# The router stage of a two-layer trunk, rearranged by token tile, with fewer unread matmuls

## The chip, the cores and the metric

The kernel runs on one NeuronCore of one Trainium2 chip. The metric is the device time of an execution in microseconds (us). TensorE is called PE, VectorE DVE, ScalarE ACT, GpSimd POOL and the engine that issues most of the loads SP, as in the profile.

## The reference

The reference is a trunk of two residual layers over 256 tokens of 1024 features, in float32. Both layers mix tokens through gated branches, and then attend to 256 memory tokens. Layer 0 ends in a dense SwiGLU. Layer 1, which matters here, ends in a mixture of eight experts:

```python
x = x + _memory_cross_attention(...)
h = _rms_norm(x, norm_ffn_g[l])
...
def _moe_swiglu(h, router, w_gu, w_down):
    logits = (t @ router).astype(jnp.float32)
    top_val, top_idx = lax.top_k(logits, TOP_K)        # 2 of 8
    w = jax.nn.softmax(top_val, axis=-1)
    combine = jnp.einsum('tk,tke->te', w, one_hot(top_idx))
    for e in range(N_EXPERTS):
        y = y + combine[:, e:e + 1] * _swiglu(t, w_gu[e], w_down[e])
```

## The kernel before, in words

The 256 tokens are two token tiles (`tt` 0 and 1) of 128. Every large product is made in float32 accuracy from rounded parts: ACT rounds an operand to its high part (`w_hi`, `hT_hi`, `eT_hi`), DVE subtracts it from the operand for the rest (`w_lo`, ...), and PE makes three matmuls, high by high, low by high and high by low (`product`, lines 587 to 589). Weights arrive in slots of 512 KB through a ring, 14 slots long in the experts' stage; SP refills a slot when DVE has counted up `lo_ready` for it. `split_to` and `e_split_to` on ACT (line 1203, 1221) and on DVE (1618, 1630) are these splits. The order of work on every engine is written out by hand, and the engines meet only in semaphores.

The change is in the stage between layer 1's cross-attention and its experts. The order there is:

- PE makes the attention's output projection in four parts: half `nb` (0 or 1) of the features, tile `tt`, the halves in banks `G` and `T`. DVE adds each part to the residual `xs` (line 1986, semaphore `xo_added`). Ahead of each of the two adds of half 1 DVE does two splits of expert weights (`e_split_to(0, E_SKIP + 2 + 2 * tt)`).
- PE transposes `xs` with `turn`: features of half 0 while the projection runs, half 1 when all four adds are done. A bank holds two blocks of features for both tiles. ACT scales the transposed blocks by the gains into `hT_f32` (`whole_turned`, line 1494, semaphore `rhT`).
- ACT squares `xs` (`half_squares`, line 1503) and takes the root; DVE forms the normalised tokens `xn` (line 2023); ACT rounds them to `xn_hi` (line 1514). The rest, `xn_lo`, is made by POOL for tile 0 (line 548) and by DVE for tile 1 (line 2050).
- PE makes the router's logits (line 1033) from `hT_f32` as plain float32 matmuls of 8 columns, half 0 of the features, then half 1.
- `keep_warm` (line 637) issues 512-column matmuls whose result nobody reads: 5 ahead of the second half of the logits, 13 behind the logits, and 4 behind the counts.
- DVE picks the two largest logits (lines 2028 to 2045, semaphore `picked`). PE counts tokens by expert (lines 1039 to 1043). DVE makes positions and the first selection (`select`), and PE gathers the first expert's tokens with it (`gather_first`, line 1059: 32 passes of 128 columns over `xn_hi` and `xn_lo`).
- ACT and DVE split the gathered rows (lines 1523, 2069), and PE begins expert 0 (`item(0, first=True)`). From there on the experts' products follow each other to the end.

Of the kernel before, what the change touches and what calls it, by code (L numbers as in the profile page):

```python
# [28 lines left out]
F32 = mybir.dt.float32  # L29
F32R = mybir.dt.float32r  # L30
I32 = mybir.dt.int32
ALU = mybir.AluOpType
ACT = mybir.ActivationFunctionType
AX = mybir.AxisListType

P = 128
D = 1024
SEQ = 256
TT = SEQ // P
KT = D // P  # L40
DEPTH = 2
# [8 lines left out]
NE = 8  # L50
# [18 lines left out]
E_ALL, E_SKIP = 70, 6  # L69
# [46 lines left out]
G_XA, G_FFN, G_MEM = 0, 16, 32  # L116
# [11 lines left out]
def trunk(nc, consts, x, mem, positions, norm_mix_g, w_in, conv_w, conv_b, conv_ln_g, conv_ln_b, pool_w,  # L128
# [3 lines left out]
    with ctx:  # L132
# [14 lines left out]
        xs = sb("xs", [P, TT, D])  # L147
        xn = sb("xn", [P, TT, D])
# [4 lines left out]
        with ExitStack() as s:  # L153
            hT_f32 = sb("hT_f32", [P, KT, SEQ], F32, s)
# [28 lines left out]
        gcol = sb("gcol", [P, G_ROWS])  # L183
# [10 lines left out]
        half_ssq = sb("half_ssq", [P, 2, TT])  # L194
        srt = sb("srt", [P, 4 * DEPTH, TT])
        rs = sb("rs", [P, 4 * DEPTH, TT])
        rt = sb("rt", [P, KT, NE])
# [91 lines left out]
        def S(name):  # L289
            if name not in names:  # L290
                names[name] = sem(name)
            return names[name]
# [207 lines left out]
        def _(pool):  # L500
# [43 lines left out]

            pool.wait_ge(S("mergedT"), 4 * DEPTH)
            pool.dma_start(merged[:, 0, :], norm_ffn_g[DEPTH - 1:DEPTH, :].to_broadcast([P, D])).then_inc(S("grow_in"), 16)
            pool.wait_ge(S("xn_hi"), 1)
            pool.tensor_tensor(xn_lo[:, 0, :], xn[:, 0, :], xn_hi[:, 0, :].bitcast(F32), ALU.subtract).then_inc(S("xn_lo0"), 1)

            pool.wait_ge(S("xn"), TT)  # L550
            pool.wait_ge(S("zeroed"), 16 * 4 * NE)
# [32 lines left out]
        def _(pe):  # L584
# [9 lines left out]
            def e_have(i, m):  # L594
                pe.wait_ge(lo_ready, e_count(i, m))
# [23 lines left out]
            def turn(src, banks, done):  # L619

                for b in banks:
                    for kt in (2 * b, 2 * b + 1):
                        for tt in range(TT):
                            mm = pe.transpose(TB[b][:, (kt % 2) * 256 + tt * P:(kt % 2) * 256 + tt * P + P],  # L624
                                              src[:, tt, kt * P:kt * P + P], ident)
                    mm.then_inc(done, 1)
# [6 lines left out]
            def keep_warm(bank, times):  # L633


                for _ in range(times):
                    pe.matmul(bank[:], w_hi[2][:, 0:P], w_hi[2][:, 0:512], start=True, stop=True)  # L637
# [382 lines left out]
                down(NF - 1)  # L1020


            for half_k in range(2):
                if half_k:
                    pe.wait_ge(S("xo_added"), 4 * DEPTH)
                    turn(xs, (2, 3), S("xT"))
                if half_k:
                    e_have(0, E_SKIP)
                    keep_warm(T[0], 5)
                pe.wait_ge(S("rhT"), 2 * half_k + 2)  # L1030
                for tt in range(TT):
                    for k in range(4 * half_k, 4 * half_k + 4):
                        mm = pe.matmul(G[tt][:, 0:NE], hT_f32[:, k, tt * P:tt * P + P], rt[:, k, :],
                                       start=(k == 0), stop=(k == KT - 1))
            mm.then_inc(S("logits"), 1)
            keep_warm(T[0], 13)
            pe.wait_ge(S("picked"), 1)

            pe.matmul(T[1][:, 0:NE], tri_lt, lg[:, 6, 0, :], start=True, stop=True)
# [143 lines left out]
        def _(act_e):  # L1183
# [304 lines left out]
            def whole_turned(banks):  # L1488

                for b in banks:  # L1490
                    act_e.wait_ge(S("xT"), 12 * (DEPTH - 1) + 8 + b + 1)
                    for kt in (2 * b, 2 * b + 1):
                        g = G_FFN + KT * (DEPTH - 1) + kt
                        ins = nc.scalar.activation(hT_f32[:, kt, :], TB[b][:, (kt % 2) * SEQ:(kt % 2) * SEQ + SEQ],
                                                   ACT.Copy, scale=gcol[:, g:g + 1])
                    ins.then_inc(S("rhT"), 1)

            def half_squares(nb):

                act_e.wait_ge(S("xo_added"), 4 * (DEPTH - 1) + 2 * nb + 2)  # L1500
                for tt in range(TT):
                    sl = slice(nb * 512, nb * 512 + 512)
                    nc.scalar.activation(xn[:, tt, sl], xs[:, tt, sl], ACT.Square,
                                         accum_out=half_ssq[:, nb, tt:tt + 1]).then_inc(S("squares"), 1)

            half_squares(0)
            whole_turned((0, 1))
            half_squares(1)
            act_e.wait_ge(S("squares_added"), 1)
            token_root(DEPTH - 1, FFN)  # L1510
            whole_turned((2, 3))
            for tt in range(TT):
                act_e.wait_ge(S("xn"), tt + 1)
                nc.scalar.activation(xn_hi[:, tt, :], xn[:, tt, :], ACT.Copy).then_inc(S("xn_hi"), 1)
# [84 lines left out]
        def _(dve):  # L1599
# [24 lines left out]
            def e_split_to(i, m_end):  # L1624

                while e_nxt[0] < m_end:
                    m = e_nxt[0]
                    j, cols = e_slot(m), slice(0, e_width(m % E_ALL))
                    dve.wait_ge(hi_ready, e_count(i, m))
                    v.tensor_tensor(e_wlo[j][:, cols], e_raw[e_raw_slot(m)][:, cols], e_whi[j][:, cols].bitcast(F32),  # L1630
                                    ALU.subtract).then_inc(lo_ready, 1)
                    e_nxt[0] += 1
# [80 lines left out]
            for l in range(DEPTH):  # L1713
# [258 lines left out]
                for nb in range(2):  # L1972
                    for tt in range(TT):
                        if l and nb:
                            split_to(DENSE)
                            e_split_to(0, E_SKIP + 2 + 2 * tt)
                        elif nb and tt == 0:
                            split_to(base + XV0 + 5)
                        elif nb:
                            rest_wide(hT_lo, hT_hi, gains(l, G_FFN), S("hT_hi"), 12 * l + 8, S("hT_lo"), (0, 1))  # L1980
                        if tt == 0:
                            dve.wait_ge(S("xproj"), 2 * l + nb + 1)
                        else:
                            dve.wait_ge(used, base + XO0 + nb + 1)
                        sl = slice(nb * 512, nb * 512 + 512)
                        v.tensor_tensor(xs[:, tt, sl], xs[:, tt, sl], (G, T)[nb][tt][:], ALU.add).then_inc(S("xo_added"), 1)
                if l:
                    break
                ahead(base + XO0 + 2)
                rest_wide(hT_lo, hT_hi, gains(l, G_FFN), S("hT_hi"), 12 * l + 8, S("hT_lo"), (2, 3))  # L1990
# [55 lines left out]

            link(v.tensor_tensor(lg[:, 10, :, 1], lg[:, 5, :, 0], lg[:, 1, :, 0], ALU.subtract))
            v.tensor_tensor(lg[:, 10, :, 1], lg[:, 10, :, 1], rs[:, j, :], ALU.mult).then_inc(S("gap"), 1)
            dve.wait_ge(S("xn_hi"), 2)
            v.tensor_tensor(xn_lo[:, 1, :], xn[:, 1, :], xn_hi[:, 1, :].bitcast(F32), ALU.subtract).then_inc(S("xn_lo1"), 1)  # L2050

            dve.wait_ge(S("counted"), 1)
            link(v.tensor_scalar(lg[:, 8].rearrange("p t e -> p (t e)"), T[1][:, 0:TT * NE], 1.0, None, ALU.add))
            link(v.tensor_tensor(lg[:, 8], lg[:, 8], lg[:, 6], ALU.mult))
# [105 lines left out]
            dve.wait_ge(S("items"), 1)  # L2160
            items = dve.snap(NE + dve.value_load(more_items[0:1, 0:1], min_val=0, max_val=NE))

            dve.wait_ge(S("gap_exp"), 1)
            link(v.tensor_scalar(lg[:, 8, :, 0], lg[:, 10, :, 0], 1.0, None, ALU.add))
            link(v.reciprocal(lg[:, 8, :, 1], lg[:, 8, :, 0]))
# [2 lines left out]
            link(v.tensor_tensor(lg[:, 9], lg[:, 7], wide(lg[:, 8, :, 2]), ALU.mult))  # L2168
            for j in range(2):
                link(v.tensor_tensor(comb[:, :, j * NE:j * NE + NE], lg[:, 3], lg[:, 9], ALU.add))  # L2170
            rest_gathered(0, (0,))
            e_split_to(0, E_SKIP + E_WRING - 1)
            rest_gathered(0, (1,))
            item(0, first=True)
# [38 lines left out]
```

## Time and profile before

| | |
|---|---|
| median of 3 plain runs | 1503.1 us (1502.52 to 1503.16) |
| the profiled execution's own time | 1506.35 us |
| its span, first to last instruction | 1504.5 us |
| mean granted TensorE clock over the span | 0.995 |
| PE / DVE / ACT / POOL busy | 99% / 78% / 67% / 5% |
| HBM traffic | 284 GB/s over the span |

Times in the profile count from the span's start. Matmuls are pipelined and their recorded lengths overlap, so the distance from start to start is what one costs.

### The profile page before, as it was taken

What the parts mean: (1) busy time and instruction counts of PE and PEld (TensorE: products, weight loads), DVE (VectorE), ACT (ScalarE), POOL (GpSimd) and SP (SyncE); (2) the same over time, 40 slices, a digit from 0 to 9 for tenths busy, and PEclk for the clock granted to TensorE, in tenths of its full rate; (3) what the DMA queues carried; (4) which work ended last, traced back from release to release, by engine and by line L of the source; (5) the groups of instructions that cost most, each with busy time, mean ns of one, the idle gap of its engine ahead of it and who ended that gap; (6) DMA issues with size and microseconds to landing.
All of it is one profiled execution on the core that took longest, in us unless ns stands there. A gap on an engine that the chain in (4) does not pass through costs nothing.

```text
span 1504.5 us, 22615 instructions
## 1 busy us (share of the span) xinstructions
PE 1489.5 (99%) x7129; PEld 1217.9 (81%) x7129; DVE 1173.0 (78%) x1412; ACT 1007.5 (67%) x1270; POOL 80.7 (5%) x97
## 2 busy tenths in 40 slices
PE   9999999999999999999999999999999999999998
PEld 7788878788887778878888888888888888888887
DVE  5578786655545588786698889888898888888888
ACT  6574566544436574657677777777787777877775
POOL 2000210111100000210020000000000000000010
PEclk9999999999999999999899999999999999999999
DMA  9445452898855445565499989999999899998994
GB/s 330 154 149 184 163 197 78 278 346 291 314 174 185 151 141 181 180 206 190 163 357 408 409 303 402 393 345 411 342 380 396 336 409 360 356 409 323 410 405 167
DMA packets 168481, 427.92 MB, mean 284 GB/s; under 512 B 17424, under 2 KB 46304, under 8 KB 168256
## 3 DMA queue, kind: packets, MB, share of 16 engines
q1 hardware_dynamic: 159744, 397.18, 72.3%
q0 software_dynamic: 8640, 29.63, 5.2%
q8 instruction: 39, 0.64, 0.2%
q14 instruction: 58, 0.48, 0.1%
HBM read 402.62 MB, written 24.12 MB: 284 GB/s over the span
## 4 chain that ended last, share of the span: by engine, by line
PE 96%; DVE 2%; ACT 2%; issue 0%; DVEq 0%; ACTq 0%
PE G L587 15%; PE G L589 15%; PE G L588 15%; PE A L589 14%; PE A L587 14%; PE A L588 14%; PE T L1091 1%; PE A L624 1%; PE T L587 1%; PE T L589 1%; PE T L588 1%; PE T L643 1%; PE T L637 1%; ACT hT_hi L1265 1%; PE G L937 0%; PE T L1049 0%
## 5 line engine op out<-in xcount | busy, mean ns | idle before, releaser
L1618 DVE TENSOR_TENSOR w_lo<-raw,w_hi 128x1024 fp32r<-128x1024 f32 x218 | 269.8, 1255 | 110.0 <-ACT w_hi L1203 109.4
L1203 ACT ACTIVATE w_hi<-raw 128x1024 fp32r<-128x1024 f32 x218 | 226.6, 1058 | 180.6 <-PE G L589 130.5
L1630 DVE TENSOR_TENSOR w_lo<-raw,w_hi 128x1024 fp32r<-128x1024 f32 (+1 forms) x240 | 265.6, 1155 | 18.0 <-ACT w_hi L1221 17.9
L1221 ACT ACTIVATE w_hi<-raw 128x1024 fp32r<-128x1024 f32 (+1 forms) x240 | 232.8, 1009 | 37.4 <-PE A L589 34.4
L587 PE MATMUL G<-w_hi,hT_hi 128*128 128x512 f32 (+1 forms) x616 | 243.7, 396 | 3.5 <-DVE hT_lo L1906 2.0
L589 PE MATMUL G<-w_lo,hT_hi 128*128 128x512 f32 (+1 forms) x616 | 239.8, 389 | 0.0
L588 PE MATMUL G<-w_hi,hT_lo 128*128 128x512 f32 (+1 forms) x616 | 239.4, 389 | 0.0
L1630 DVE TENSOR_TENSOR w_lo<-spare_m,w_hi 128x1024 fp32r<-128x1024 f32 (+1 forms) x160 | 181.6, 1151 | 0.9
L1221 ACT ACTIVATE w_hi<-spare_m 128x1024 fp32r<-128x1024 f32 (+1 forms) x160 | 156.7, 1004 | 11.3 <-PE A L589 10.8
L587 PE MATMUL A<-w_hi,eT_hi 128*128 128x512 f32 (+1 forms) x396 | 150.9, 381 | 0.0
L589 PE MATMUL A<-w_lo,eT_hi 128*128 128x512 f32 (+1 forms) x396 | 149.1, 376 | 0.0
L588 PE MATMUL A<-w_hi,eT_lo 128*128 128x512 f32 (+1 forms) x396 | 149.0, 376 | 0.0
L588 PE MATMUL G<-w_hi,eT_lo 128*128 128x512 f32 (+1 forms) x384 | 144.4, 376 | 0.0
L589 PE MATMUL G<-w_lo,eT_hi 128*128 128x512 f32 (+1 forms) x384 | 144.2, 376 | 0.0
L587 PE MATMUL G<-w_hi,eT_hi 128*128 128x512 f32 (+1 forms) x384 | 144.2, 375 | 0.0
L587 PEld LDWEIGHTS G<-w_hi,hT_hi 128*128 128x128 f32 x616 | 115.7, 188 | 32.5 <-issue 3.1
L589 PEld LDWEIGHTS G<-w_lo,hT_hi 128*128 128x128 f32 x616 | 115.7, 188 | 26.7
L588 PEld LDWEIGHTS G<-w_hi,hT_lo 128*128 128x128 f32 x616 | 115.7, 188 | 25.6 <-issue 0.5
L587 PE MATMUL A<-w_hi,e_aT_hi 128*128 128x512 f32 x340 | 134.8, 396 | 0.0
L589 PE MATMUL A<-w_lo,e_aT_hi 128*128 128x512 f32 x340 | 134.3, 395 | 0.0
L588 PE MATMUL A<-w_hi,e_aT_lo 128*128 128x512 f32 x340 | 134.3, 395 | 0.0
L1630 DVE TENSOR_TENSOR w_lo<-spare_h,w_hi 128x1024 fp32r<-128x1024 f32 (+1 forms) x80 | 91.3, 1165 | 8.4 <-ACT w_hi L1221 7.4
(416 smaller groups left out, 2363.9 us busy)
## 6 DMA issues: line engine op xcount, KB each, us to landing
raw<-in_moe_w_gu SPq DMA_DIRECT2D x114, 512.0 KB, 7.8
spare_m<-in_moe_w_gu SPq DMA_DIRECT2D x71, 512.0 KB, 8.1
raw<-in_moe_w_down SPq DMA_DIRECT2D x70, 512.0 KB, 8.4
raw<-in_w_gate SPq DMA_DIRECT2D x128, 256.0 KB, 3.1
spare_m<-in_moe_w_down SPq DMA_DIRECT2D x49, 512.0 KB, 8.1
raw<-in_ffn_w_gu SPq DMA_DIRECT2D x88, 256.0 KB, 4.4
raw<-in_moe_w_gu SPq DMA_DIRECT2D x56, 384.0 KB, 5.3
raw<-in_w_in SPq DMA_DIRECT2D x80, 256.0 KB, 4.4
```

The source lines that it names most:

```text
L587: pe.matmul(dst, a_hi, b_hi, start=first, stop=False)
L588: pe.matmul(dst, a_lo, b_hi, start=False, stop=False)
L589: return pe.matmul(dst, a_hi, b_lo, start=False, stop=last)
L624: mm = pe.transpose(TB[b][:, (kt % 2) * 256 + tt * P:(kt % 2) * 256 + tt * P + P], src[:, tt, kt * P:kt * P + P], ident)
L637: pe.matmul(bank[:], w_hi[2][:, 0:P], w_hi[2][:, 0:512], start=True, stop=True)
L643: mm = pe.transpose(dst[:, c * SEQ + tt * P:c * SEQ + tt * P + P], src(tt, slice(c * P, c * P + P)), ident)
L1091: mm = pe.transpose(T[c // 4][:, (c % 4) * P:(c % 4) * P + P], e_act[:, c * P:c * P + P], ident)
L1203: nc.scalar.activation(w_hi[slot(k)][:], buffer[:], ACT.Copy).then_inc(hi_ready, 1)
L1221: nc.scalar.activation(e_whi[j][:, 0:width], e_raw[e_raw_slot(m)][:, 0:width], ACT.Copy).then_inc(hi_ready, 1)
L1265: ins = nc.scalar.activation(dst[:, kt, :], bank, ACT.Copy, scale=gain[:, kt:kt + 1])
L1618: v.tensor_tensor(w_lo[slot(k)][:], buffer[:], w_hi[slot(k)][:].bitcast(F32), ALU.subtract).then_inc(lo_ready, 1)
L1630: v.tensor_tensor(e_wlo[j][:, cols], e_raw[e_raw_slot(m)][:, cols], e_whi[j][:, cols].bitcast(F32), ALU.subtract).then_inc(lo_ready, 1)
```

## The change

PE: the second half of the features is transposed tile by tile (`turn_late`), each tile into a bank of its own and as soon as that tile's add is done, and the logits' matmuls stand between the transposes, tile by tile (`logits_of`). The 5 unread matmuls ahead of the logits are gone, and behind the logits stand 7 instead of 13. ACT: the squares and the scales of the second half follow tile by tile (`half_squares(nb, tt)`, `late_turned`). DVE: one split instead of two ahead of each add of half 1; the third follows the adds, the fourth follows the selection, and the weights of the combination are computed behind the first split of gathered rows. The rest `xn_lo` of tile 1 moves from DVE to POOL, behind that of tile 0.

```diff
--- before.py
+++ after.py
@@ -544,8 +544,9 @@
 
             pool.wait_ge(S("mergedT"), 4 * DEPTH)
             pool.dma_start(merged[:, 0, :], norm_ffn_g[DEPTH - 1:DEPTH, :].to_broadcast([P, D])).then_inc(S("grow_in"), 16)
-            pool.wait_ge(S("xn_hi"), 1)
-            pool.tensor_tensor(xn_lo[:, 0, :], xn[:, 0, :], xn_hi[:, 0, :].bitcast(F32), ALU.subtract).then_inc(S("xn_lo0"), 1)
+            for tt in range(TT):
+                pool.wait_ge(S("xn_hi"), tt + 1)
+                pool.tensor_tensor(xn_lo[:, tt, :], xn[:, tt, :], xn_hi[:, tt, :].bitcast(F32), ALU.subtract).then_inc(S(f"xn_lo{tt}"), 1)
 
             pool.wait_ge(S("xn"), TT)
             pool.wait_ge(S("zeroed"), 16 * 4 * NE)
@@ -1020,20 +1021,31 @@
                 down(NF - 1)
 
 
-            for half_k in range(2):
-                if half_k:
-                    pe.wait_ge(S("xo_added"), 4 * DEPTH)
-                    turn(xs, (2, 3), S("xT"))
-                if half_k:
-                    e_have(0, E_SKIP)
-                    keep_warm(T[0], 5)
-                pe.wait_ge(S("rhT"), 2 * half_k + 2)
-                for tt in range(TT):
-                    for k in range(4 * half_k, 4 * half_k + 4):
-                        mm = pe.matmul(G[tt][:, 0:NE], hT_f32[:, k, tt * P:tt * P + P], rt[:, k, :],
-                                       start=(k == 0), stop=(k == KT - 1))
+            def turn_late(tt):
+
+                pe.wait_ge(S("xo_added"), 4 * (DEPTH - 1) + 3 + tt)
+                for kt in range(4, KT):
+                    mm = pe.transpose(TB[2 + tt][:, (kt - 4) * P:(kt - 4) * P + P], xs[:, tt, kt * P:kt * P + P], ident)
+                mm.then_inc(S("xT"), 1)
+
+            def logits_of(tt, k0):
+
+                for k in range(k0, k0 + 4):
+                    mm = pe.matmul(G[tt][:, 0:NE], hT_f32[:, k, tt * P:tt * P + P], rt[:, k, :],
+                                   start=(k == 0), stop=(k == KT - 1))
+                return mm
+
+            turn_late(0)
+            pe.wait_ge(S("rhT"), 2)
+            logits_of(0, 0)
+            turn_late(1)
+            logits_of(1, 0)
+            for tt in range(TT):
+                pe.wait_ge(S("rhT"), 3 + tt)
+                mm = logits_of(tt, 4)
             mm.then_inc(S("logits"), 1)
-            keep_warm(T[0], 13)
+            e_have(0, E_SKIP)
+            keep_warm(T[0], 7)
             pe.wait_ge(S("picked"), 1)
 
             pe.matmul(T[1][:, 0:NE], tri_lt, lg[:, 6, 0, :], start=True, stop=True)
@@ -1495,20 +1507,31 @@
                                                    ACT.Copy, scale=gcol[:, g:g + 1])
                     ins.then_inc(S("rhT"), 1)
 
-            def half_squares(nb):
-
-                act_e.wait_ge(S("xo_added"), 4 * (DEPTH - 1) + 2 * nb + 2)
-                for tt in range(TT):
-                    sl = slice(nb * 512, nb * 512 + 512)
-                    nc.scalar.activation(xn[:, tt, sl], xs[:, tt, sl], ACT.Square,
-                                         accum_out=half_ssq[:, nb, tt:tt + 1]).then_inc(S("squares"), 1)
-
-            half_squares(0)
+            def half_squares(nb, tt):
+
+                act_e.wait_ge(S("xo_added"), 4 * (DEPTH - 1) + 2 * nb + tt + 1)
+                sl = slice(nb * 512, nb * 512 + 512)
+                nc.scalar.activation(xn[:, tt, sl], xs[:, tt, sl], ACT.Square,
+                                     accum_out=half_ssq[:, nb, tt:tt + 1]).then_inc(S("squares"), 1)
+
+            def late_turned(tt):
+
+                act_e.wait_ge(S("xT"), 12 * (DEPTH - 1) + 10 + tt + 1)
+                for kt in range(4, KT):
+                    g = G_FFN + KT * (DEPTH - 1) + kt
+                    ins = nc.scalar.activation(hT_f32[:, kt, tt * P:tt * P + P], TB[2 + tt][:, (kt - 4) * P:(kt - 4) * P + P],
+                                               ACT.Copy, scale=gcol[:, g:g + 1])
+                ins.then_inc(S("rhT"), 1)
+
+            half_squares(0, 0)
+            half_squares(0, 1)
             whole_turned((0, 1))
-            half_squares(1)
+            half_squares(1, 0)
+            late_turned(0)
+            half_squares(1, 1)
             act_e.wait_ge(S("squares_added"), 1)
             token_root(DEPTH - 1, FFN)
-            whole_turned((2, 3))
+            late_turned(1)
             for tt in range(TT):
                 act_e.wait_ge(S("xn"), tt + 1)
                 nc.scalar.activation(xn_hi[:, tt, :], xn[:, tt, :], ACT.Copy).then_inc(S("xn_hi"), 1)
@@ -1973,7 +1996,7 @@
                     for tt in range(TT):
                         if l and nb:
                             split_to(DENSE)
-                            e_split_to(0, E_SKIP + 2 + 2 * tt)
+                            e_split_to(0, E_SKIP + 1 + tt)
                         elif nb and tt == 0:
                             split_to(base + XV0 + 5)
                         elif nb:
@@ -1985,6 +2008,7 @@
                         sl = slice(nb * 512, nb * 512 + 512)
                         v.tensor_tensor(xs[:, tt, sl], xs[:, tt, sl], (G, T)[nb][tt][:], ALU.add).then_inc(S("xo_added"), 1)
                 if l:
+                    e_split_to(0, E_SKIP + 3)
                     break
                 ahead(base + XO0 + 2)
                 rest_wide(hT_lo, hT_hi, gains(l, G_FFN), S("hT_hi"), 12 * l + 8, S("hT_lo"), (2, 3))
@@ -2046,9 +2070,6 @@
 
             link(v.tensor_tensor(lg[:, 10, :, 1], lg[:, 5, :, 0], lg[:, 1, :, 0], ALU.subtract))
             v.tensor_tensor(lg[:, 10, :, 1], lg[:, 10, :, 1], rs[:, j, :], ALU.mult).then_inc(S("gap"), 1)
-            dve.wait_ge(S("xn_hi"), 2)
-            v.tensor_tensor(xn_lo[:, 1, :], xn[:, 1, :], xn_hi[:, 1, :].bitcast(F32), ALU.subtract).then_inc(S("xn_lo1"), 1)
-
             dve.wait_ge(S("counted"), 1)
             link(v.tensor_scalar(lg[:, 8].rearrange("p t e -> p (t e)"), T[1][:, 0:TT * NE], 1.0, None, ALU.add))
             link(v.tensor_tensor(lg[:, 8], lg[:, 8], lg[:, 6], ALU.mult))
@@ -2160,6 +2181,8 @@
             dve.wait_ge(S("items"), 1)
             items = dve.snap(NE + dve.value_load(more_items[0:1, 0:1], min_val=0, max_val=NE))
 
+            e_split_to(0, E_SKIP + 4)
+            rest_gathered(0, (0,))
             dve.wait_ge(S("gap_exp"), 1)
             link(v.tensor_scalar(lg[:, 8, :, 0], lg[:, 10, :, 0], 1.0, None, ALU.add))
             link(v.reciprocal(lg[:, 8, :, 1], lg[:, 8, :, 0]))
@@ -2168,7 +2191,6 @@
             link(v.tensor_tensor(lg[:, 9], lg[:, 7], wide(lg[:, 8, :, 2]), ALU.mult))
             for j in range(2):
                 link(v.tensor_tensor(comb[:, :, j * NE:j * NE + NE], lg[:, 3], lg[:, 9], ALU.add))
-            rest_gathered(0, (0,))
             e_split_to(0, E_SKIP + E_WRING - 1)
             rest_gathered(0, (1,))
             item(0, first=True)
```

## Rows read from the trace of the kernel before

**Rows 1.** The page: the chain that ended last, share of the span by engine.

```profile
PE 96%; DVE 2%; ACT 2%; issue 0%; DVEq 0%; ACTq 0%
```

**Rows 2.** Stretches: us; busy PE, PEld, DVE, ACT, POOL; granted clock; DMA share; GB/s.

```profile
711.80:713.86 2.06, 1.66 (x15) 1.66 (x15) 2.06 (x2) 0.35 (x1) 0.00 (x0) 1.00 0.97 358
713.86:716.20 2.34, 2.03 (x11) 1.94 (x11) 0.86 (x3) 1.38 (x5) 0.00 (x0) 0.50 1.03 345
...
718.70:721.70 3.00, 3.00 (x17) 3.00 (x15) 0.47 (x1) 2.71 (x3) 2.35 (x1) 0.50 0.03 5
...
724.70:727.50 2.80, 2.80 (x8) 2.12 (x8) 1.37 (x4) 2.10 (x3) 0.00 (x0) 0.50 0.00 0
...
729.70:733.30 3.60, 3.57 (x33) 3.60 (x33) 2.36 (x11) 0.60 (x1) 0.00 (x0) 1.00 0.00 0
```

**Rows 3.** Chain of work from 708 to 734 us: start, length, what.

```profile
714.62 1.97 PE A L624 x8
716.59 2.13 PE T L637 x5
718.72 3.21 PE G L1033 x16
721.93 5.73 PE T L637 x13
...
729.73 3.76 PE T L1059 x32
```

**Rows 4.** Instructions in order of time, 708 to 734 us: start, length, engine, line.

```profile
708.75 2.35 DVE L1630 TENSOR_TENSOR w_lo<-raw,w_hi 128x1024 fp32r<-128x1024 f32 x2
...
709.11 0.40 PE L589 MATMUL T<-w_lo,oT_hi 128*128 128x512 f32 x1
...
709.35 1.04 PE L624 MATMUL A<-cst,xs 128*128 128x128 f32 x8
...
711.02 0.68 DVE L1986 TENSOR_TENSOR xs<-xs,T 128x512 f32<-128x512 f32 x1
...
711.40 0.40 PE L589 MATMUL T<-w_lo,oT_hi 128*128 128x512 f32 x1
...
712.20 2.10 PE L1033 MATMUL G<-rt,hT_f 128*128 128x8 f32 x16 [0.41 <-ACT hT_f L1494]
...
713.88 0.68 DVE L1986 TENSOR_TENSOR xs<-xs,T 128x512 f32<-128x512 f32 x1
714.59 0.63 ACT L1503 ACTIVATE xn<-xs 128x512 f32<-128x512 f32 x1 [2.44 <-DVE xs L1986]
...
715.96 0.16 DVE L2018 TENSOR_TENSOR ssq<-half_ssq 128x2 f32<-128x2 f32 x1 [1.40 <-ACT xn L1503]
...
716.36 1.55 ACT L1494 ACTIVATE hT_f<-A,gcol 128x256 f32<-128x256 f32 x4
...
716.69 2.48 DVE L2023 SCALAR_TENSOR_TENSOR xn<-xs,rs,merged 128x1024 f32<-128x1024 f32 x2
...
721.97 0.24 DVE L2028 COPY lg<-G 128x8 f32<-128x8 f32 x2 [2.80 <-PE G L1033]
...
724.53 0.18 DVE L2045 TENSOR_TENSOR lg<-lg 128x16 f32<-128x16 f32 x1
...
724.89 1.22 DVE L2050 TENSOR_TENSOR xn_lo<-xn,xn_hi 128x1024 fp32r<-128x1024 f32 x1
...
731.00 0.17 DVE L2164 TENSOR_SCALAR lg<-lg 128x2 f32<-128x2 f32 x1 [0.96 <-DVE more_items L2159]
...
732.45 0.69 DVE L2069 TENSOR_TENSOR eT_lo<-T,eT_hi 128x512 fp32r<-128x512 f32 x1
```

**Rows 5.** A stretch of the expert products, same columns as rows 2.

```profile
1200.00:1300.00 100.00, 100.00 (x470) 82.14 (x470) 88.64 (x89) 77.03 (x90) 1.08 (x2) 1.00 0.97 371
```

**Rows 6.** PE's waits from 733 us on.

```profile
PE A L1177 <- ACT ye_hi L1551: 0.6, 1, 0.6
```

**Rows 7.** POOL's adds of 128x512 elsewhere: duration min/median/max in ns, first and last start.

```profile
L531 POOL TENSOR_TENSOR merged<-merged,gates x8: 1293/1302/2304, 191.8 to 643.6; 128x512 f32<-128x512 f32 x8
```


## The prediction

> **What bounds the kernel now.** I read the page first. The chain of work that ended last lies on TensorE (PE) for 96% [rows 1], so only what moves PE's end counts. The table of stretches shows the one place where PE is busy with little of value: from 713.9 to 727.5 us its granted clock is 0.50, the lower of its two levels (1.2 GHz against 2.4), and on either side it is 1.00 [rows 2]. That is the router stage. The chain through it [rows 3] reads: add of the residual's last quarters behind weight splits on VectorE (DVE), eight transposes, five unread matmuls, sixteen passes of logits, thirteen unread matmuls (5.73 us), the counts, four unread matmuls, the gather (32 passes), the first expert product at 733.49 (729.73 plus 3.76). Behind it PE is busy 100 us in 100 [rows 5], and the only wait that the list of PE's waits names from 733 on is 0.6 us in the tail [rows 6]. The DMA engines are 97% busy there, but no wait of PE names them. So I take it that the start of the first expert product carries to the end one for one, and everything below is a sum for that start.
>
> **The adds.** Now the add of (half 1, tile 0) waits behind two splits, starts at 711.02 and ends at 711.70; two more splits push the last add to 713.88, end 714.56 [rows 4]; the times of single instructions below are from there too. After the change one split stands before each. The first, from 708.75, ends at about 709.9; the bank is complete at 709.51 (709.11 plus 0.40), so that add runs 709.9 to 710.6. The second split fills the time to 711.75; the last product ends at 711.80, so the last add runs 711.8 to 712.5: 2.05 us earlier. The third split goes behind it, into time in which DVE waited (idle until 715.96). The fourth goes behind the selection, where DVE sat idle 0.96 us until 731.00 and then ran the weights of the combination until 732.4; those 1.4 us move behind the split of the gathered rows. That split of gathered rows starts at 732.45, set by ScalarE (ACT) and not by DVE, so a 1.2 us split from 731.0 just fits; the next weight splits end some 1.4 us later than now, still ahead of PE, which takes 6 x 0.21 = 1.3 us (100 us for 470 matmuls, [rows 5]) for each of the four tiles that lie ready. I cost both at nothing; without the cover it would be up to 1.2 us.
>
> **Turns, scales, logits.** PE: four transposes at 0.13 each (8 in 1.04 us at the full clock) from 711.65 to 712.2; eight passes of tile 0's first half (0.131 each: 16 in 2.10) to 713.25; four transposes to 713.8; eight passes to 714.8. ACT: squares of (1,0) from 712.15, 0.65 us (the first of the pair at 714.59 takes 0.63); then four scales of 128x128. The trace has no such form: the 128x256 ones take 1.55 us for four, and half of that is what half the columns would take if nothing were fixed. Something is, so I take 0.3 each, 1.2 us a tile, bounds 0.8 and 1.55. That gives tile 0 at 714.0, squares of (1,1) to 714.7, root at 714.9, tile 1 scaled by 716.3 (up to 717.0). PE then has eight passes left: done at 717.4 at full clock. At the lower clock a pass takes 3.21/16 = 0.20 us [rows 3] and the whole ends at 718.6. I take 718.2. DVE's two scalings to xn (2.48 us, now from 716.69) start 1.25 us earlier, at 715.4, and end at 717.9: a floor just below it. So the first copy of the logits, now 721.97, comes at 718.3, 3.7 us earlier. Removing five unread matmuls (2.13 us of the chain) is in this sum.
>
> **Picks and the cover.** From that copy to the last sum of the picks is 2.74 us (724.71 less 721.97), so 721.05. Now PE isn't ready for it: thirteen unread matmuls at 5.73/13 = 0.44 us hold it until 727.66. Seven at 0.44 take 3.1 us, 718.2 to 721.3. The counts start at about 721.4: 6.2 us earlier. From there to the gather is 2.07 us at full clock (729.73 less 727.66), some 0.5 us more if the six passes ahead of DVE run at the lower one. The remainder of the second tile's xn, 1.22 us on DVE at 724.89, goes to GpSimd (POOL). It was hidden under the thirteen matmuls on DVE and would not be now. On POOL it stands behind its brother (2.35 us): start 717.9, ends 720.2 and 722.6, ahead of a gather at 723.5 to 724.0. POOL's waits behind it (row numbers) come forty us later.
>
> **Sum.** Gather at 723.8, 3.76 us long, first product 727.6 against 733.49: 5.9 us, if the clock is back by the gather. The profiled execution took 1506.35 us, so 1500.4. The median of the plain runs shown is 1503.1, 3.25 less. A straight shift gives 1497.2. But the rows also suggest why plain runs may be shorter: the stretch of slow clock costs different amounts in different executions, and a plain run that has less of it has less for this change to take away. At the other end all 3.25 us are of that kind, and the result is 1500.4. I take a point between, somewhat nearer the upper end: **1499.2**, with 1497 to 1501 as this case's own range.
>
> The rows show PE's clock falling at about 713.9, after 2 us of short 8-column passes and idle time, and rising at 727.5 only after 5.7 us of unbroken 512-column matmuls. The earlier five didn't raise it. The Trainium skill (TensorE: Matmul & The Clock Gate, Part 1, "What's actually happening" and the note on the warm-up budget) says that the slow clock is the default which activity releases, and that the number of slow matmuls varies from run to run of one kernel; its Part 4 adds that transposes don't count as activity in the same way. The trace agrees with the first (0.50 until 727.5); the second no row here shows. By that rule giving up unread matmuls speaks against the change.
>
> **Rival A, the clock stays down (could be slower).** Place: the gather and the first expert products. Seven matmuls end after 3.1 us, where the rows show a rise only after 5.7. Then the logits end at 718.6 or later, the counts take the extra 0.5, and the gather starts at 724.5 to 725. A 128-column pass at the lower clock isn't in the trace; its neighbours are 0.20 (logits) and 1.97/8 = 0.25 (transposes), against 0.12 now (3.76/32), so 32 take 6.4 to 7.9 us, 2.7 to 4.1 more. Then 512-column products run at 0.44 instead of 0.21 until the clock is back, nothing to thirteen of them (the count that preceded the rise): up to 3.0 us. The product stream is then equivalent to one that starts at 730.9 to 735.9, against 733.5: 2.6 us won to 2.4 lost on the profiled execution. Set against plain runs with less slow clock it is 1502 to 1507 us. It decides as soon as the clock is 0.50 over the whole gather; it ends slower than before when several products go slowly too. For it: seven is less than thirteen, and nothing else in the stage is dense. Against it: two dense stretches come close to each other now (seven matmuls, four, then the gather at once), and in the rows four matmuls and the gather kept the clock at 1.00 [rows 2].
>
> **Rival B, half of it.** The clock returns, but late or only for a while, or ACT's narrow scales take 0.39 and POOL's second remainder is late. POOL's f32 adds of 128x512 take 1.3 or 2.3 us [rows 7], so a pair of 128x1024 may take 2 x 4.1 us in place of 2 x 2.35 and end at 726.1; it decides once the pair passes 5.9 us. Gain 1.5 to 3 us on the median: 1500.1 to 1501.6, no change that can be told.
>
> **Rival C, the start doesn't carry.** The product stream would be fed by DMA engines that are 97% busy, and an earlier start meets the same landings. For it the DMA share; against it that PE waits for nothing there and that the DMA engines are at 0.03 and less from 718.7 on [rows 2], with all slots full. It gives 1503.
>
> **Numbers.** A measurement of this kernel can tell about 0.2%, 3 us, from no change. Forecast 0.50 (most of it over 3 us); rival A 0.32, of which 0.11 slower by over 3 us, 0.03 faster and the rest the same; rival B 0.13; rival C 0.05. Faster 0.47, same 0.42, slower 0.11. Range: from the forecast's lower end, 1497, to 1504.8, which leaves out the upper third of rival A.
>
> **What would show it.** The profile after should have the last add at about 712.5; the logits' copy near 718.3; seven unread matmuls of 0.44 us; counts at once behind them; POOL's second remainder over before the gather; DVE's split of gathered rows set by ACT. The decisive row is the granted clock over the gather: 1.00 and 3.8 us, or 0.50 and over 6. Wrong would be the whole if the first product starts before 729 and the end doesn't follow, or if the gather waits for POOL.

## The result, and the profile after

The changed kernel takes 1509.36 us (median of 6, 1508.23 to 1509.52) against 1502.74 for the kernel before (median of 6, 1502.46 to 1503.16). The ratio is 1.0043, 95% interval 1.0033 to 1.0053: 6.6 us or 0.4% slower, small but clear of the noise, where 1499.2 was forecast and 1504.8 was the upper end. The profiled execution after took 1509.25 us, span 1507.6.

First the instructions of the router stage in order of time (start, length, engine, line, tiles):

```profile
707.28 0.69 DVE L2009 TENSOR_TENSOR xs<-xs,G 128x512 f32<-128x512 f32 x1 [0.27 <-PE G L590]
...
710.96 0.69 DVE L2009 TENSOR_TENSOR xs<-xs,T 128x512 f32<-128x512 f32 x1
...
711.77 1.16 ACT L1522 ACTIVATE hT_f<-A,gcol 128x128 f32<-128x128 f32 x4
...
716.71 3.33 PE L638 MATMUL T<-w_hi 128*128 128x512 f32 x7
716.75 4.67 POOL L549 TENSOR_TENSOR xn_lo<-xn,xn_hi 128x1024 fp32r<-128x1024 f32 x2 [63.27 <-ACT xn_hi L1537]
716.89 0.24 DVE L2052 COPY lg<-G 128x8 f32<-128x8 f32 x2
717.17 0.17 DVE L2060 TENSOR_REDUCE lg<-lg 128x2 f32<-128x16 f32 x1
717.37 1.78 DVE L2061 TENSOR_TENSOR lg<-lg 128x16 f32<-128x16 f32 x1
...
719.18 2.27 DVE L2062 TENSOR_TENSOR lg<-lg,cst 128x16 f32<-128x16 f32 x1
...
723.16 0.17 DVE L2069 TENSOR_TENSOR lg<-lg 128x16 f32<-128x16 f32 x1
...
723.39 0.60 PE L1051 MATMUL T<-lg,cst 128*128 128x8 f32 x2 [3.34 <-DVE lg L2069]
```

Counted from the second add of half 0, the last unchanged point on the way (707.28 here, 708.14 before), the first half of the stage did what was forecast. The last add starts 3.68 us on instead of 5.74 [rows 4], which is 2.06 earlier. The four narrow scales take 1.16 us. The first copy of the logits comes 9.6 us on; 10.2 was forecast (718.3 less 708.14).

Then two rows stand out: a VectorE (DVE) operation on 16 numbers a partition takes 1.78 us and the next 2.27, where the same operations otherwise take 0.17. They stand in time exactly over the 4.67 us of GpSimd (POOL), whose two instructions of 2.35 us end at about 719.1 and 721.4, as the two DVE operations do. The picks take 6.44 us (716.89 to 723.33) instead of the 2.74 before. PE is through with the seven unread matmuls at 720.0 and stands still until 723.39.

The stretches of the same trace, columns as in rows 2:

```profile
720.10:723.40 3.30, 0.01 (x1) 0.01 (x1) 2.99 (x11) 0.00 (x0) 1.32 (x1) 0.50 0.00 0
723.40:727.40 4.00, 4.00 (x15) 3.61 (x16) 1.74 (x11) 2.10 (x3) 0.00 (x0) 0.50 0.00 0
727.40:734.10 6.70, 6.70 (x33) 6.70 (x32) 3.51 (x10) 0.60 (x1) 0.00 (x0) 0.50 0.27 81
734.10:739.20 5.10, 5.10 (x14) 4.04 (x14) 4.64 (x5) 2.60 (x3) 0.00 (x0) 0.50 0.65 197
739.20:745.00 5.80, 5.80 (x26) 4.64 (x26) 4.02 (x5) 4.41 (x5) 0.00 (x0) 1.00 0.80 266
```

The granted clock, which rows 2 have at 1.00 from 727.5 on, is at 0.50 over the counts, the whole gather (the stretch from 727.4) and the first products. It fell at 715.3, ahead of the held-up picks, when PE had waited 0.56 us for ScalarE and begun the last short logits' passes. It comes back at 739.2, when PE has been busy without a break since 723.4, the last 5 us with 512-column products. The chain shows the lengths (start, length, what):

```profile
725.69 1.91 PE T L638 x4
727.60 6.72 PE T L1071 x32
...
734.85 0.43 PE A L589
```

The gather is 6.72 us long instead of 3.76 [rows 3]. Four unread matmuls that cost 1.03 us before take 1.91. Products stand 0.43 us apart instead of 0.23.

### The profile page after: what moved, and what is told of

Its sections match the earlier page's. It is cut to its first block, busy times and chain, and to the rows that moved or that the text cites. A ratio compares the mean times of both kernels' runs of the same rounds, so it can differ in the third digit from the quotient of the medians.

```text
span 1507.6 us, 22597 instructions
## 1 busy us (share of the span) xinstructions
PE 1489.4 (99%) x7118; PEld 1218.1 (81%) x7118; DVE 1176.7 (78%) x1411; ACT 1008.0 (67%) x1274; POOL 83.0 (6%) x98
## 4 chain that ended last, share of the span: by engine, by line
PE 95%; ACT 2%; DVE 2%; issue 0%; DVEq 0%; ACTq 0%
PE G L588 15%; PE G L590 15%; PE G L589 15%; PE A L588 14%; PE A L590 14%; PE A L589 14%; PE T L1103 1%; PE T L588 1%; PE T L590 1%; PE T L589 1%; PE A L625 1%; PE T L644 1%; ACT hT_hi L1277 1%; PE G L938 0%; PE T L1071 0%; PE T L1061 0%
```

## The experiments

All times are medians; the kernel before ran beside each group, at 1502.7 to 1502.8. A ratio to before is given with its 95% interval where it decides. "The rest" is xn_lo, what rounding xn to its high part leaves. The expectations, written ahead of each run, weigh two theories. The clock theory says that the loss comes from giving up unread matmuls, so that the clock is low over counts, gather and first products. The port theory says that it comes from GpSimd's two instructions, which hold up VectorE's small ones; "port" is their name for what the two engines share.

**A second profile of the kernel before.** No edit.

> The kernel before, unchanged, for a second profile, since only one of its 23 plain runs was as slow as the profiled one (1506.4 against 1502.2 to 1503.3). If the execution to execution difference is TensorE's clock in the router stage, a profile of about 1502.7 us shows the clock back at 1.00 earlier, and counts and gather 3 to 4 us earlier relative to the last add; if the difference lies elsewhere, the stage looks as in the first profile.

It took 1502.3 us. Stretches, then instructions:

```profile
717.20:719.00 1.80, 1.79 (x16) 1.79 (x17) 1.22 (x2) 1.60 (x2) 0.60 (x1) 1.00 0.01 5
719.00:723.70 4.70, 4.70 (x16) 3.74 (x16) 4.05 (x17) 2.30 (x4) 1.77 (x1) 0.64 0.02 3
...
725.90:729.50 3.60, 3.59 (x32) 3.60 (x33) 2.36 (x11) 0.60 (x1) 0.00 (x0) 1.00 0.00 0
```

```profile
707.39 0.69 DVE L1986 TENSOR_TENSOR xs<-xs,G 128x512 f32<-128x512 f32 x1 [0.27 <-PE G L589]
...
719.20 0.24 DVE L2028 COPY lg<-G 128x8 f32<-128x8 f32 x2 [0.78 <-PE G L1033]
...
719.68 1.12 DVE L2037 TENSOR_TENSOR lg<-lg 128x16 f32<-128x16 f32 x1
...
723.68 0.28 PE L1039 MATMUL T<-lg,cst 128*128 128x8 f32 x2
```

```profile
725.91 0.30 PE L1059 MATMUL T<-sel,xn_hi 128*128 128x128 f32 x1
...
729.51 0.45 PE L587 MATMUL A<-w_hi,eT_hi 128*128 128x512 f32 x1
```

In this execution the clock is at 1.00 over the logits (1.95 us for sixteen passes, 3.21 in rows 3), the thirteen unread matmuls last 4.7 us instead of 5.73, and the gather starts 18.5 us behind the add, against 21.6 in the first profile (729.73 less 708.14). The clock is low for 3.4 us here and was for 13.7 there. The two executions differ by 4.05 us: 3.1 lie between the add and the gather, 0.75 ahead of the add (708.14 against 707.39, at a clock of 1.00 in both), 0.1 behind. So most of the 3.25 us by which the first was longer than the median, but not all, was TensorE's clock in this stage. One operation of the picks is held up in the kernel before too, at 719.68 (1.12 us instead of 0.17), under GpSimd's single instruction, and the thirteen matmuls hide it. The account of the change is made against this profile, from the same add. Counts begin 16.29 us on before and 16.11 after: 0.2 won. From there to the gather 2.23 and 4.00: 1.8 lost. Gather to first product 3.60 and 6.73: 3.1 lost. From the first product to the end of the span 771.1 and 773.5: 2.4 lost, the twelve slow products. The sum is 7.1; the two executions differ by 6.95.

**Only the second rest to GpSimd, in the kernel before.**

```diff
-            pool.wait_ge(S("xn_hi"), 1)
-            pool.tensor_tensor(xn_lo[:, 0, :], ...)
+            for tt in range(TT):
+                pool.wait_ge(S("xn_hi"), tt + 1)
+                pool.tensor_tensor(xn_lo[:, tt, :], ...)
...
-            dve.wait_ge(S("xn_hi"), 2)
-            v.tensor_tensor(xn_lo[:, 1, :], ...).then_inc(S("xn_lo1"), 1)
```

> The kernel before with only the second remainder moved from VectorE to GpSimd. Theory port: small operations of the picks are held up by 1.9 us in the trace (GpSimd works from 719.2 to 723.9, the picks begin at 722.0), but the thirteen unread matmuls last until 727.7 and hide it: 1502.7, no change. Theory clock: no change in time and no long small operations in the trace.

1509.54 us, ratio 1.0046 (1.0033 to 1.0059): this edit alone costs as much as the whole change. Both theories missed it: the cover was counted from the first profile, in which all thirteen matmuls were slow and would have lasted until 727.7.

```profile
718.98 4.71 POOL L549 TENSOR_TENSOR xn_lo<-xn,xn_hi 128x1024 fp32r<-128x1024 f32 x2 [64.83 <-ACT xn_hi L1515]
...
720.27 1.12 DVE L2038 TENSOR_TENSOR lg<-lg 128x16 f32<-128x16 f32 x1
721.42 2.31 DVE L2039 TENSOR_TENSOR lg<-lg,cst 128x16 f32<-128x16 f32 x1
```

```profile
724.40:725.60 1.20, 0.02 (x1) 0.00 (x0) 1.03 (x7) 0.00 (x0) 0.00 (x0) 1.00 0.00 0
725.60:728.30 2.70, 2.64 (x14) 2.39 (x15) 1.80 (x12) 2.10 (x3) 0.00 (x0) 0.78 0.00 0
728.30:735.20 6.90, 6.90 (x34) 6.81 (x32) 3.77 (x11) 0.60 (x1) 0.00 (x0) 0.50 0.00 0
```

Two small operations again last as long as GpSimd's instructions (1.12 and 2.31 us), though VectorE does 1.22 us of work less. The thirteen matmuls end at 724.4, before the picks. PE stands still for 1.2 us and does short passes behind that; the clock, 1.00 when it stops, falls to 0.50 at 727.1, during the four unread matmuls ahead of the gather, which takes 6.7 us.

**Only the eleven unread matmuls given up, in the kernel before.**

```diff
-                    keep_warm(T[0], 5)
...
-            keep_warm(T[0], 13)
+            keep_warm(T[0], 7)
```

> The kernel before with only the 11 unread matmuls given up (0 ahead of the logits' second half, 7 behind). Theory clock: counts start 2.9 us earlier, but at the lower clock (+0.9), the gather takes 3.0 more and the products 2.5 more: 1505 to 1507 against 1502.7. Theory port: nothing of it changes here, so the 2.9 us are won: about 1500.

1509.39 us, ratio 1.0033 (1.0022 to 1.0043). Its runs lie in two groups: four of twelve at 1503.9 to 1505.0, eight at 1509.3 to 1510.1. The profiled one is of the latter, with the clock at 0.50 for 23.9 us:

```profile
727.50:734.20 6.70, 6.70 (x33) 6.69 (x32) 3.65 (x10) 0.60 (x1) 0.00 (x0) 0.50 0.00 0
```

No operation of the picks is held up there. Without the five matmuls PE waits 2.35 us for ScalarE's scales, the clock falls at 715.0, and the copy of the logits comes 13.5 us behind the add (720.71 less 707.19), 1.7 later than in the second profile of before. The direction is the clock theory's, the size 2.4 us beyond its upper end. So each of the two parts alone makes the kernel slower by as much as both together, as if they spent the same thing.

**Thirteen instead of seven behind the logits, in the changed kernel.**

```diff
-            keep_warm(T[0], 7)
+            keep_warm(T[0], 13)
```

> The changed kernel with 13 unread matmuls behind the logits instead of 7; all else as changed (1509.4 us). Theory clock: too little dense work lets TensorE's clock stay at 0.50 over the gather (6.7 us instead of 3.8) and over the first dozen expert products (0.43 instead of 0.23 us each). Thirteen give the clock back before the gather, so 3.0 + 2.5 us come back: about 1503.5. Theory port: GpSimd's two remainders hold up two small VectorE operations (1.8 and 2.3 us instead of 0.17), and PE's idle time in that delay is the loss; thirteen matmuls only fill it, and the time stays at 1509 or so. Theory both: nearly as the clock theory, 1503 to 1504, because the thirteen end (722.5) before the held-up picks do (723.3).

1507.43 us, 1.9 better than changed; neither theory's number.

```profile
716.60:722.60 6.00, 5.95 (x14) 4.16 (x14) 5.73 (x10) 2.65 (x3) 4.71 (x2) 0.50 0.00 1
722.60:723.70 1.10, 0.03 (x1) 0.03 (x1) 0.95 (x6) 0.00 (x0) 0.00 (x0) 0.94 0.00 0
723.70:726.00 2.30, 2.28 (x14) 1.78 (x15) 1.44 (x9) 2.08 (x3) 0.00 (x0) 1.00 0.00 0
726.00:732.70 6.70, 6.69 (x32) 6.70 (x33) 3.76 (x12) 0.62 (x2) 0.00 (x0) 0.51 0.26 81
```

The thirteen did bring the clock back (0.94 in the second stretch, 1.00 over the counts). But PE stands still from 722.6 to 723.7 because of the held-up picks (they still hold operations of 2.00 and 2.30 us), then makes counts and four short matmuls, and the clock is at 0.50 again for the gather.

**Both rests on VectorE, seven matmuls.** GpSimd makes none; the two stand behind the picks.

```diff
-            for tt in range(TT):
-                pool.wait_ge(S("xn_hi"), tt + 1)
-                pool.tensor_tensor(xn_lo[:, tt, :], ...)
...
+            dve.wait_ge(S("xn_hi"), 2)
+            for tt in range(TT):
+                v.tensor_tensor(xn_lo[:, tt, :], ...).then_inc(S(f"xn_lo{tt}"), 1)
```

> The changed kernel with both remainders xn_lo on VectorE behind the picks, none on GpSimd; 7 unread matmuls. Theory port: picks end 3.7 us earlier, the two remainders (2.4 us) fit a wait of 1.3 us and cost 1.1: 1506.8 or less. Theory clock alone: no gain, 1509.4 to 1510.5. Theory both: 1506.8, with the clock still at 0.50 over the gather; if the shorter idle time brings the clock back too, 1502 or less.

1505.06 us, 4.3 better than changed, though VectorE does 2.35 us more. No small operation is long. The port theory's 1506.8 or less holds; what is left is the clock:

```profile
720.10:724.00 3.90, 2.35 (x14) 1.85 (x15) 3.69 (x12) 2.10 (x3) 0.00 (x0) 0.94 0.00 0
724.00:730.80 6.80, 6.79 (x32) 6.80 (x33) 3.74 (x12) 0.60 (x1) 0.00 (x0) 0.50 0.27 80
```

It is at 0.94 in the counts and at 0.50 over the gather. It falls at 723.7, in the 1.5 us in which PE waits for the selection, which now stands behind the two rests. That the wait is the cause isn't shown by this run.

**Both rests on VectorE and thirteen matmuls.** The two edits above together.

> Both remainders on VectorE and 13 unread matmuls behind the logits (1505.1 with 7). If the clock at the gather is what is left, thirteen last 5.7 us, delay the counts by up to 2.9 and bring the clock back: gather 3.8 instead of 6.8, products at once at full clock, net 1502.5 to 1503. If the idle time between the counts and the gather takes the clock down again whatever stands before, 1506 to 1508.

1501.12 us, ratio to before 0.9987 (0.9978 to 0.9996), 1.4 us below the range expected.

```profile
716.70:722.30 5.60, 5.60 (x14) 4.43 (x15) 4.94 (x19) 4.44 (x5) 0.00 (x0) 0.50 0.02 4
...
724.50:728.10 3.60, 3.57 (x33) 3.56 (x32) 2.39 (x6) 0.60 (x1) 0.00 (x0) 1.00 0.05 6
```

The thirteen cover the picks to the end, the clock comes back and stays, and the gather takes 3.6 us. The four versions of the changed kernel in one table (us):

| | 7 matmuls | 13 matmuls |
|---|---|---|
| rests on GpSimd | 1509.36 | 1507.43 |
| rests on VectorE | 1505.06 | 1501.12 |

**Held-up picks kept, PE's idle time shortened.** Rests on GpSimd as changed, 18 instead of 7 behind the logits, 8 instead of 4 behind the counts.

```diff
-            keep_warm(T[0], 7)
+            keep_warm(T[0], 18)
...
-            keep_warm(T[0], 4)
+            keep_warm(T[0], 8)
```

> The changed kernel with both remainders on GpSimd as changed, 18 unread matmuls behind the logits and 8 instead of 4 between counts and gather. The two VectorE operations stay held up (1.8 and 2.3 us). If the port's delay costs what it does through the slow clock that follows PE's idle time, covering it brings the clock back before the gather and leaves only the delay itself: picks end at about 723.3 in the profile after's time, against counts at 722.3 in the version with both remainders on VectorE and 13 matmuls (1501.1), so 1502 to 1503.5. If the delay costs by itself, 1506 or more.

1503.65 us, just above the range expected: 5.7 of the 6.6 us are back, with the hold-up untouched. PE's idle time ahead of the counts is 1.41 us instead of 3.34.

```profile
716.86 5.99 PE L638 MATMUL T<-w_hi 128*128 128x512 f32 x18
...
717.97 2.00 DVE L2061 TENSOR_TENSOR lg<-lg 128x16 f32<-128x16 f32 x1
...
720.01 2.32 DVE L2062 TENSOR_TENSOR lg<-lg,cst 128x16 f32<-128x16 f32 x1
...
724.26 0.39 PE L1051 MATMUL T<-lg,cst 128*128 128x8 f32 x2 [1.41 <-DVE lg L2069]
```

```profile
727.34 0.22 PE L1071 MATMUL T<-sel,xn_hi 128*128 128x128 f32 x1
...
730.86 0.45 PE L588 MATMUL A<-w_hi,eT_hi 128*128 128x512 f32 x1
```

Gather to first product is 3.5 us at full clock. Two of eleven runs took 1507.9, so even this cover doesn't hold the clock every time. Idle times ahead of the counts of 1.1 to 1.2 us, with four matmuls behind the counts, were followed by a slow gather in two profiles above; 1.41 us, with eight, is followed by a fast one. So the length of that idle time alone doesn't decide. The hold-up itself, against the version with both rests on VectorE and thirteen matmuls, is worth about 2.5 us; this is an estimate, since the two versions also differ in their unread matmuls and in who makes the rests.

**GpSimd's instruction cut into eight.**

```diff
-                pool.tensor_tensor(xn_lo[:, tt, :], xn[:, tt, :], ...)
+                for c in range(8):
+                    sl = slice(128 * c, 128 * c + 128)
+                    part = pool.tensor_tensor(xn_lo[:, tt, sl], xn[:, tt, sl], ...)
```

> The changed kernel with both remainders on GpSimd, each in eight instructions of 128 columns instead of one of 1024. If GpSimd holds the port for a whole instruction, each small VectorE operation waits for one slice at most (about 0.3 to 0.6 us instead of 1.8 and 2.3), so the picks end 1 to 3 us earlier; but more of them are hit. 1506.5 to 1508.5. If the two engines only share bandwidth, the long operations stay at about 2 us in all and the time at 1509.

1506.07 us, 3.3 better than changed and just below the range expected. First the tile's instructions on GpSimd (duration min/median/max in ns), then instructions in order of time:

```profile
L551 POOL TENSOR_TENSOR xn_lo<-xn,xn_hi x16: 449/455/462, 716.7 to 722.9; 128x128 fp32r<-128x128 f32 x16
```

```profile
717.26 0.17 DVE L2063 TENSOR_REDUCE lg<-lg 128x2 f32<-128x16 f32 x1
...
717.67 0.33 DVE L2065 TENSOR_TENSOR lg<-lg,cst 128x16 f32<-128x16 f32 x1
```

No VectorE operation now waits longer than one slice of 0.455 us. Over the same GpSimd work a two-input operation takes 0.32 to 0.48 when it meets one, and the one-input reductions stay at 0.17. GpSimd's own work grows from 4.7 to 6.7 us without delaying the gather. So what holds VectorE up is one whole GpSimd instruction, not a share of bandwidth. PE's idle time ahead of the counts is down to 0.41 us, and yet the gather is slow, behind seven matmuls:

```profile
724.50:731.20 6.70, 6.70 (x33) 6.64 (x32) 3.45 (x10) 0.60 (x1) 0.00 (x0) 0.50 0.29 81
```

So with the hold-up nearly gone, seven matmuls still go with a slow gather.

**Matmuls where PE waits.** Both rests on VectorE, 3 and 2 unread matmuls between the logits' groups, 11 behind them, 8 behind the counts.

```diff
             turn_late(1)
             logits_of(1, 0)
+            e_have(0, E_SKIP)
+            keep_warm(T[0], 3)
             for tt in range(TT):
                 pe.wait_ge(S("rhT"), 3 + tt)
                 mm = logits_of(tt, 4)
+                if tt == 0:
+                    keep_warm(T[0], 2)
...
-            keep_warm(T[0], 7)
+            keep_warm(T[0], 11)
...
-            keep_warm(T[0], 4)
+            keep_warm(T[0], 8)
```

> Both remainders on VectorE, and unread matmuls where PE waits or does 8-column work: 3 and 2 between the logits' groups, 11 behind the logits, 8 instead of 4 between the counts and the gather. If the slow clock is what is left, it stays at 1.00 all through or returns before the gather: first expert product 4 to 6 us earlier than with 7 and 4, 1499 to 1501. If only the port mattered, nothing is won over 1505 and the added matmuls cost up to 2 us.

1500.85 us, ratio to before 0.9988 (0.9979 to 0.9997): within noise of the 1501.12 above, and 0.1% faster than the kernel before.

```profile
708.29 0.69 DVE L2009 TENSOR_TENSOR xs<-xs,G 128x512 f32<-128x512 f32 x1 [0.27 <-PE G L587]
...
721.68 0.28 PE L1051 MATMUL T<-lg,cst 128*128 128x8 f32 x2
```

```profile
728.15 0.45 PE L585 MATMUL A<-w_hi,eT_hi 128*128 128x512 f32 x1
```

First product 19.9 us behind the add, against 22.1 in the second profile of before and 26.8 after. The clock isn't at 1.00 all through: it is low from 717.6 to 721.1, and back before the counts.

**Which gap takes the clock, and how few matmuls do.** Three variants:

> Both remainders on VectorE, 7 unread matmuls behind the logits, 8 instead of 4 between the counts and the gather (1505.1 with 7 and 4, 1501.1 with 13 and 4). If the idle time ahead of the gather (1.5 us there) is what takes the clock down, the four more keep it up: 1501 to 1502. If the clock must have come back behind the logits first, 1504 to 1505.

1503.12 us (seven and eight, rests on VectorE), between the two forecasts, with runs from 1500.13 to 1506.82: filling the gap ahead of the gather helps in some executions and not in others. The profiled one (1503.35) has the clock fall during the gather, at 726.5, though PE had waited only 0.61 us.

> As dense_bridges (1500.85), with 8 instead of 11 unread matmuls behind the logits. There eleven at the lower clock ended 1.3 us after the picks. If the clock comes back all the same, 1499.8; if eight are too few at the lower clock, 1503 or more.

1500.93 us, 1.1 above the forecast for a clock that comes back, and three of eleven at 1503.15 to 1503.37; eleven matmuls gave 1500.03 to 1501.83.

> As dense_bridges, with 6 and 4 instead of 3 and 2 unread matmuls between the logits' groups, 11 behind them. If that keeps the clock at 1.00 through the logits, the eleven last 2.6 us instead of 4.4 and end with the picks; the added five cost up to 1.2 us ahead of the logits: 1500 to 1501. If the clock falls all the same, 1502.

1501.86 us, two of eleven at 1505. The profiled execution is one of these two (1505.09). In it the clock did stay at 1.00 through the logits and the counts, and fell in the middle of the gather:

```profile
725.40:728.10 2.70, 2.61 (x24) 2.64 (x24) 1.55 (x4) 0.60 (x1) 0.00 (x0) 1.00 0.00 0
728.10:729.90 1.80, 1.80 (x11) 1.80 (x11) 1.60 (x7) 0.00 (x0) 0.00 (x0) 0.50 0.48 86
```

More matmuls among the logits cost their own time and won nothing. Together the three variants leave open which gap takes the clock.

## Why the prediction was wrong, by its own steps

**The frame held.** PE waits for nothing behind the first product but the same 0.6 us, and every profiled version's end came 771.1 to 773.5 us behind its first product, the longer ones where the first products were slow; rival C is out.

**The adds, turns, scales and logits held** within 0.6 us, and 2.2 us were won up to the logits' copy (11.81 us behind the add before, 9.61 after).

**The step that failed is the one on the second tile's remainder.** The prediction moved 1.22 us of VectorE's work to GpSimd, asked only when GpSimd would be done, and counted the picks at an unchanged 2.74 us. They took 6.44, because GpSimd's two instructions lie over them and each holds a two-input VectorE operation until it ends. In the first profile of before the single one on GpSimd was over by 721.50 and the picks began at 721.97, so the rows showed nothing; in the second, with the clock up, the picks begin earlier and meet it for 1.12 us. That both remainders end before the gather was right (721.4), and rival B's worry about a slow GpSimd pair was idle: it ran at 2.35 us each. The contention ran the other way. The rows of before showed no small operation under a GpSimd instruction, but rows 7 had equal adds at 1.3 and 2.3 us, a sign of contention, and the prediction used it for GpSimd's side alone. The Trainium skill (SBUF — State Buffer, "Who interferes with whom") says that a VectorE instruction with two inputs in SBUF contends with a GpSimd instruction that reads SBUF, and that issue order decides who blocks; the traces agree: GpSimd's work was under way first, the two-input operations took 1.78 and 2.27 us, and the reduction just ahead of them took 0.17 under the same GpSimd work.

**The second miss is the weight on the clock.** The forecast took the clock to be back by the gather. Rival A, given 0.32, named the mechanism, its place and nearly its price: a gather of 6.4 to 7.9 us (6.7 measured) and up to thirteen slow products (twelve). Its total of 1502 to 1507 was too low on two counts. It allowed at most 2.4 us of loss against the profiled execution, where the stretch from the add to the end grew by 4.0 (796.4 to 800.3), for it had no idle time of PE from held-up picks in it. And from the profiled execution's time plus 2.4, 1508.8, it took off another 1.8 us for plain runs with less slow clock, while the plain runs after are all about as long as the profiled one (1508.23 to 1509.52).

**The third is the size of the gain.** The sum set the change against a profile whose stage was slow. It had the counts 6.2 us earlier; but they start 19.5 us behind the add there (727.66 less 708.14) and 16.3 in the second profile, so 3.2 of the 6.2 weren't there in the usual execution. The term for the five matmuls ahead of the logits (2.13 us) is part of that: in the second profile PE waits another 1.1 us for the scales behind them, so they delay nothing. With every other step right, the forecast's first product (727.6, 19.5 us behind the add) against 22.1 in the second profile would have won 2.7 us of 1502.74, about 1500.1, the upper end of the forecast and not its midpoint. The suspicion that the profiled execution was long for the clock's sake was right in the main.

**What the loss consists of.** The 6.6 us are 2.2 won up to the logits' copy and then lost again by the hold-up, and some 7 of slow clock over counts, gather and first products. The hold-up's own delay explains about 2.5 us by the estimate above (1503.65 against 1501.12). In every profile the clock fell while PE stood still or did short passes, or within 1 us behind them, and both parts of the change add such stretches: the hold-up adds 3.3 us of standing still, and six fewer matmuls behind the logits leave it uncovered. This fits that each alone costs the whole (1509.54 and 1509.39) and that undoing one alone returns only 1.9 or 4.3. That unread matmuls alone give 5.7 us back with the hold-up in place shows that most of the loss goes by way of the clock; which idle time or which short passes take it down is not shown. The rest of the change, tile by tile turns, spread splits and the five matmuls given up ahead of the logits, is worth about 1.6 us together (1501.12 against 1502.77, with one more rest on VectorE than before).

What stays open is why one kernel's executions fall into groups (1503.9 and 1509.4 with the same code). The mean granted clock of each plain run goes with the groups: 0.997 in the three at 1503.9, 0.995 in the one at 1505.0, 0.992 in the eight at 1509.3 to 1510.1. But no execution of the faster group of that kernel was profiled, and what sets the clock off differently in equal code is not known.

## What to carry to other kernels

A matmul that nobody reads can be the cheapest instruction of a stage, if it keeps the clock up for what follows: before taking some away, find what PE does until the next long run of products, and price that run at the lower clock. Moving work to an idle engine isn't free for the engine it leaves: look at which small operations it will lie over, cut it into short instructions, or leave it where a wait already covers it. And when the profiled execution is longer than the median, find out what in it the plain runs don't have (here a second profile showed it), before summing against it.

## What the runs showed of the hardware

A GpSimd tensor_tensor of 128x1024 f32 (2.35 us) holds a VectorE tensor_tensor of 128x16 for all that is left of it; with 128x128 slices (0.455 us) the longest hold-up fell from 2.3 to under 0.5 us. Reductions and a copy from PSUM were not held. Two tensor_scalars with one tensor input in SBUF, 0.17 us otherwise, took 0.38 and 0.39 under the slices. A 128-column pass takes 0.21 us at the lower clock (6.72/32) and 0.11 at the upper (3.60/32), so the lower clock costs short passes as much, in proportion, as 512-column ones. With equal code the clock's low stretch in the router stage differed from execution to execution: 13.7 us in one profile of the kernel before, 3.4 in the other.
